# Six more expert dots on TensorE, and pick steps moved from two units to five earlier ones

**Profile.** The page is one execution under the profiler, slowest core; times in us unless marked ns, Lnnn a source line. Parts: engine busy times, 40 slices in busy tenths (PEclk is TensorE's granted clock), DMA queues, the critical chain, the costliest instruction groups (busy, mean ns, idle before and its releaser), DMA issues.

```text
span 2095.9 us, 27844 instructions
## 1 busy us (share of the span) xinstructions
PE 1790.6 (85%) x10780; PEld 1590.0 (76%) x10780; DVE 1551.0 (74%) x2043; ACT 856.1 (41%) x1312; POOL 477.7 (23%) x438
## 2 busy tenths in 40 slices
PE   7999999999999989656655235699999999999995
PEld 6999999999998877555644234588878888888884
DVE  5464444444565449999999999877878888888988
ACT  5444444444443421022222877534334334343342
POOL 0000000010053013453333767012211222212211
PEclk9999999999999999877877555799999999999998
DMA  9555555555467569989999899289999999999995
GB/s 312 158 168 168 168 170 171 171 171 166 143 189 281 191 232 418 422 363 426 392 382 395 336 397 426 96 333 351 393 378 367 392 375 381 381 380 372 369 387 212
DMA packets 293540, 627.82 MB, mean 300 GB/s; under 512 B 10365, under 2 KB 223406, under 8 KB 234959
## 3 DMA queue, kind: packets, MB, share of 16 engines
q0 software_dynamic: 48400, 343.95, 40.9%
q1 hardware_dynamic: 244558, 282.20, 39.5%
q10 hardware_dynamic: 496, 0.58, 0.1%
HBM read 622.45 MB, written 8.44 MB: 301 GB/s over the span
## 4 chain that ended last, share of the span: by engine, by line
PE 66%; DVE 19%; DVEq 5%; issue 4%; DMA 3%; ACT 1%; POOL 1%; another core or an unknown queue 1%; SPq 0%; POOLq 0%; ACTq 0%
PE ps L1761 33%; PE ps L1464 23%; DVE u_ring L1346 10%; DVEq L1301 4%; PE ps L1624 4%; PE ps L1646 2%; DMA u_ring<-in_peer_u,idx_all 2%; DMA v_raw<-in_peer_v 1%; DVE ones_d L1378 1%; DVE ones L1378 1%; PE ps L1569 1%; PE ps L1550 1%; PE ps L1559 0%; DVE pick L1334 0%
## 5 line engine op out<-in xcount | busy, mean ns | idle before, releaser
L1123 DVE TENSOR_TENSOR w_lo<-raw,w_hi 128x2048 fp32r<-128x2048 f32 x112 | 259.1, 2313 | 331.2 <-ACT w_hi L697 331.1
L1464 PE MATMUL ps<-act_hi,w_hi 128*128 128x256 f32 x1536 | 440.3, 287 | 4.9 <-DVE act_lo L1248 2.9
L1464 PE MATMUL ps<-act_hi,w_lo 128*128 128x256 f32 x1536 | 434.6, 283 | 0.0
L1464 PE MATMUL ps<-act_lo,w_hi 128*128 128x256 f32 x1536 | 434.5, 283 | 0.0
L1064 ACT ACTIVATE v_hi<-v_raw 128x2048 fp32r<-128x2048 f32 x128 | 245.3, 1917 | 423.6 <-PE ps L1761 414.9
L1761 PE MATMUL ps<-v_hi,c_hi 128*128 128x512 f32 x1024 | 406.6, 397 | 6.7 <-DVE c_lo L1426 6.7
L1761 PE MATMUL ps<-v_hi,c_lo 128*128 128x512 f32 x1024 | 405.5, 396 | 0.0
L1761 PE MATMUL ps<-v_lo,c_hi 128*128 128x512 f32 x1024 | 403.3, 394 | 0.0
L1346 DVE CUSTOM_DVE_ANT_0 u_ring<-u_ring,ps 128x2048 f32<-128x2048 f32 x159 | 359.8, 2277 | 14.6 <-DMA u_ring<-in_peer_u,idx_all 14.3
L1424 DVE TENSOR_TENSOR v_lo<-v_raw,v_hi 128x2048 fp32r<-128x2048 f32 x128 | 293.7, 2294 | 94.1 <-ACT v_hi L1064 94.0
L697 ACT ACTIVATE w_hi<-raw 128x2048 fp32r<-128x2048 f32 x112 | 214.1, 1911 | 262.5 <-PE ps L1464 217.8
(11 more groups left out here) (225 smaller groups left out, 2095.5 us busy)
## 6 DMA issues: line engine op xcount, KB each, us to landing
v_raw<-in_peer_v SPq DMA_DIRECT2D x128, 1024.0 KB, 7.0
raw<-in_w_in SPq DMA_DIRECT2D x80, 1024.0 KB
raw<-in_w_out SPq DMA_DIRECT2D x16, 1024.0 KB
wq_raw<-in_peer_w_q SPq DMA_DIRECT2D x8, 2048.0 KB, 19.0
raw<-in_w_br_a SPq DMA_DIRECT2D x16, 512.0 KB
bias_by_query<-bias_by_distance POOLq DMA_DIRECT2D x1, 4096.0 KB, 21.1
bias_st<-bias_by_query POOLq DMA_DIRECT2D x16, 256.0 KB, 4.7
raw<-in_w_br_b SPq DMA_DIRECT2D x16, 256.0 KB
```

The source lines that it names most:

```text
L1123: nc.vector.tensor_tensor(w_lo[:, j % NHL], raw[:, j % NRAW], w_hi[:, j % NHL].bitcast(F32), ALU.subtract).then_inc(lo_done, 1)
L1464: last = nc.tensor.matmul(out_ap, w_parts[wp][:, slot, k], act_parts[ap][:, k], start=(k == k0 and m == 0), stop=(k == k1 - 1 and m == 2))
```

**Old kernel.**

| | before |
|---|---|
| median of 3 runs | 2097.63 us (2091.3 to 2100.59) |
| the profiled execution | 2097.23 us, span 2095.9 us |
| PE busy | 1790.6 us (85%) |
| DVE busy | 1551.0 us (74%) |
| ACT busy | 856.1 us (41%) |
| POOL busy | 477.7 us (23%) |
| HBM | 301 GB/s over the span |
| chain that ended last | PE 66%, DVE 19%; of single lines, the dots of VectorE (L1346) 10% |

**Computes.**

```python
s1, i1 = lax.top_k(s[:, :, 0], PEER_TOPK)
s2, i2 = lax.top_k(s[:, :, 1], PEER_TOPK)
cand_s = (s1[..., :, None] + s2[..., None, :]).reshape(n, PEER_HEADS, PEER_TOPK * PEER_TOPK)
cand_i = (i1[..., :, None] * PEER_KEYS + i2[..., None, :]).reshape(n, PEER_HEADS, PEER_TOPK * PEER_TOPK)
top_s, pos = lax.top_k(cand_s, PEER_TOPK)
experts = jnp.take_along_axis(cand_i, pos, axis=-1)
g = jax.nn.softmax(top_s, axis=-1).astype(h.dtype)
...
a = jax.nn.gelu(jnp.einsum("td,thkd->thk", xc, u_tab[ec]))
return jnp.einsum("thk,thkd->td", gc * a, v_tab[ec])
```

**Modification.** TensorE takes 26 dots in place of 20: position 12 is added in units 3 to 6, and positions 9 and 12 of unit 2, of which GpSimd had 12. GpSimd has no dots in unit 2 any more; position 7 there goes to VectorE. The diagonals six positions later may now fall in the next unit, and the steps of the gelu behind a unit move back by two or three positions. The pick steps that units 8 and 9 held shrink from 20 and 16 to 16 and 0, and units 3 to 7 hold 26 each in place of 22.

```diff
-STEPS_BY_UNIT = {0: 13, 1: 16, 2: 20, 8: 20, 9: 16, 10: 0, 11: 0}
+STEPS_BY_UNIT = {0: 13, 1: 16, 2: 20, 8: 16, 9: 0, 10: 0, 11: 0}
...
 def on_pool(u, k):
 
-    return (u == 2 or u >= PH) and k in (2, 7, 12) and (u, k) not in ((2, 2), (11, 12))
+    return u >= PH and k in (2, 7, 12) and (u, k) != (11, 12)
...
 def on_pe(u, k):
 
-    return 3 <= u < PH and k in (0, 3, 6, 9)
+    return 3 <= u < PH and k in (0, 3, 6, 9, 12) and (u, k) != (7, 12) or u == 2 and k in (9, 12)
...
-        count = STEPS_BY_UNIT.get(u, 22)
+        count = STEPS_BY_UNIT.get(u, 26)
...
-                if c > 2:
+                if c == PH:
                     squared(c - 1)
-                if c == PH:
                     tanh_of(c - 1)
                     picks_turned(0)
-            if c != PH and k == 6:
+            if k == 3 and c != PH and c > 2:
+                squared(c - 1)
+            if k == 8 and c != PH:
                 tanh_of(c - 1)
...
-            if k >= 6 and on_pe(c, k - 6):
-                diagonal(c, k - 6)
-            if c > 0 and k == (8 if c == 1 else 0 if c == PH else 5):
+            if on_pe(*EARLY[max(PTOP * c + k - 6, 0)]):
+                diagonal(*EARLY[PTOP * c + k - 6])
+            if c > 0 and k == (8 if c <= 2 else 0 if c == PH else 7):
                 gelu_argument(c - 1)
-            if c > 0 and k == (13 if c == 1 else 1 if c == PH else 10):
+            if c > 0 and k == (13 if c <= 2 else 1 if c == PH else 12):
                 coefficients(c - 1)
```

**Effect.** The edit hardly moved the run time (-0.29%).

The changed kernel takes 2092.09 us (median of 12 runs, 2086.92 to 2095.7), the kernel before 2097.45 us (12 runs, 2091.3 to 2104.78): a ratio of 0.9971, interval 0.9957 to 0.9985. It is faster by 5.4 us, 0.3%. The two profiled executions differ by more, spans of 2095.9 and 2086.7 us; of these 9.2 us only 4.6 lie in the stage of the change.

A forecast was written before the change was run, and what follows sets the result against it. VectorE was taken to bound the stage from about 0.86 to 1.32 ms. Gains of 9.1 + 2.2 - 1.7 = 9.6 us, less 1.5 us lost, gave 8 us gained: 2089.5 us, range 2081 to 2099.

The forecast's parts named there:

- The bound: From about 0.86 to 1.32 ms VectorE bounds the kernel; its dots stood idle 0.2 us in all.
- What the shorter list gains: On VectorE, units three to seven: 9.1 us plus 2.2 us less 1.7 us, 9.6 us gained.
- four dots of 2.28 us: One dot leaves VectorE in each of the fourth to seventh units: 9.1 us gained.
- a collision with GpSimd in the third unit: GpSimd's two dots leave the third unit; VectorE's index shift falls from 2.37 to 0.18 us: about 2.2 us gained.
- six diagonals: Six short diagonals of 0.28 us are added to VectorE: 1.7 us lost.
- What the moved pick steps cost: The ninth and tenth units ask for gathers faster, 39 us a unit at 427 GB/s: 1.5 us lost.
- rows that had landed ahead: Ninth and tenth units: rows already in the ring of eight slots cover most of the gathers' shortfall.
- The price of the steps: The 20 moved pick steps keep their price on VectorE, 0.69 us each as an estimate: 14 us.
- The rows behind the forecast: Pick steps move from units with transfers at 425 to 427 GB/s to units with room on average.
- The way to the other side: Gathers bound the tenth and eleventh units, 39 us against 31: up to 16 us back, about 2104 us; slower 0.07.

**Why the forecast held, and which of its terms did not.**

The forecast was 2089.5 us, 8 us gained, in a range of 2081 to 2099; measured were 2092.1 us, 5.4 us gained. Where the kernel was bound and which way each term would go was right. Two terms were mis-sized, and their errors cancelled in part: by the traces of the stage 14.6 us were gained where 9.6 had been counted, and 10.0 us given back where 1.5 had been. That the time came within 3 us of the forecast is in part luck.

The main cause of the outcome is the tenth unit of the stage. Emptied of VectorE's pick steps, it ran at the pace of the transfers, 427 GB/s from end to end: of the 11.6 us of VectorE's work that left it only 2.4 us were saved.

**The bound.** The forecast said that VectorE's list sets the length of this stage. Before, its dots had 0.2 us of idle time ahead of them, and with the dots moved alone, the pick steps left where they were, the units that lost a dot each took 40.5 to 41.8 us in place of 43.2 to 43.9, and the kernel 2084.9 us in place of 2096.6. This was right.

**What the shorter list gains.** The forecast summed 9.1 us for four dots of 2.28 us, 2.2 us for a collision with GpSimd in the third unit, less 1.7 us for six diagonals: 9.6 us. Measured with the pick steps left in place were 11.7 us. The term that was most too small is the third unit: it fell by 4.8 us, from 50.3 to 45.6 us, where 2.2 had been counted, because a wait of 2.32 us for ScalarE's scores and a second slow instruction of VectorE (0.73 us in place of 0.16) went with the collision. The unit changed alone made the kernel 4.8 us faster. The fourth to seventh units gave more than counted too, 10.2 us by the trace where four dots less four diagonals come to 8.0; VectorE's waits for the products of its diagonals, 2.4 us before, were gone there.

**What the moved pick steps cost.** The forecast gave 1.5 us for this, on the ground that rows that had landed ahead would cover most of the shortfall in the ninth and tenth units. This step failed by size. The price of the steps was near: 14 us by estimate, 12.8 us measured in the units they moved to. What their removal saved was not. The tenth unit (unit 9, the units counted from 0) lost all its 16 pick steps; VectorE's work in it fell from 43.45 to 31.85 us, and VectorE then waited 10.4 us there for gathers, with the transfers at 427 GB/s throughout. The moved pick steps alone made the kernel 10.3 us slower; in the trace 6.8 us of that lie in units 3 to 9, and 2.4 us in a longer wait for ScalarE in unit 2, which is not shown to come from them. Beside the moved dots they cost 7.2 us by the medians (2092.1 against 2084.9; the two kernels were timed against separate runs of the kernel before) and 10.0 us in the stage (436.80 against 426.80). This is the main reason why the change brings 5.4 us and not some 12. With half the bytes for the gathers of that unit and nothing else changed, the unit took 32.75 us in place of 42.80 and the kernel 2083.3 us.

**What the moved steps let in.** Not all the bytes of that unit are gathers. Two loads of rows of `v_tab`, for the sum that follows, start when the last pick step is done. In the kernel before they start at 1232.9 us, with unit 10; with the pick steps gone from unit 9 they start at 1186.8 us, with unit 9, in which VectorE waits for gathers. From the transfers of the changed kernel between 1180 and 1235 us (packets, MB, share; then count, KB each, median us to landing):

```profile
q1 hardware_dynamic: 288, 2.10, 9.0%
...
v_raw<-in_peer_v SPq DMA_DIRECT2D x2, 1024.0 KB, 11.8
```

Unit 9 moves 18.3 MB in all, 16.2 MB of gathers and these 2.1 MB. At 427 GB/s the two loads are 4.9 us of its 42.8, as an estimate. No run held them back, so how much of the 10.4 us of waiting is theirs stays open; half the bytes of the gathers, with the loads left in place, ended nearly all of it. The forecast did not count them.

**The rows behind the forecast.** It had the steps move from units whose transfers ran at 425 to 427 GB/s to units with room. The windows that it read lie elsewhere: those of 426 and 425 GB/s in units 10 and 11, and that of 427 in units 3 and 4, to which steps moved. In the kernel before, the transfers of units 8 and 9, which lost the steps, ran at 315 and 384 GB/s, and those of units 3 to 7 at 379 to 424.

**Why the landed rows did not cover it.** The ring has eight slots, but it was not full of landed rows as the tenth unit began. In the unit ahead of it the transfers ran at only 289 GB/s, with a share of 0.77, while the engines took the unit's 16 dots (in the kernel before 315 GB/s, 0.80). The third dot of VectorE in unit 9 already waited 2.56 us. The forecast counted on rows in the ring without a look at the rate in the unit ahead, which the trace of the kernel before also shows. In numbers: 40.46 us at 289 GB/s are 11.7 MB, while the 16 positions of a unit use 16.8 MB. The pause lies early in unit 8. GpSimd's timeline and the windows of the changed kernel there:

```profile
1148.79 1.42 POOL L641 DMA_INDIRECT u_ring<-in_peer_u,idx_all  x1 [4.92 <-DVE early_dots L1347]
1152.63 0.95 POOL L641 DMA_INDIRECT u_ring<-in_peer_u,idx_all  x1 [2.41 <-DVE early_dots L1347]
1156.03 4.98 POOL L650 TENSOR_TENSOR u_ring<-u_ring,h 128x512 f32<-128x512 f32 x4 [2.45 <-DVE early_dots L1347]
1161.14 0.98 POOL L641 DMA_INDIRECT u_ring<-in_peer_u,idx_all  x1
```

```profile
1155.00:1160.00 5.00, 0.57 (x3) 0.60 (x4) 5.00 (x5) 4.93 (x15) 3.98 (x4) 0.50 0.42 177
1160.00:1165.00 5.00, 1.97 (x9) 1.67 (x9) 4.75 (x19) 4.97 (x13) 3.95 (x5) 0.50 0.47 151
```

Between 1143.9 and 1161.1 us GpSimd started only two gathers: it waited 9.8 us in all for dots of VectorE and then took 5.0 us for a product, and the next gathers stand behind that product in its order. So the ring ran down in unit 8 while GpSimd was held, and at the transfers' rate it did not fill again in unit 9. The kernel before has the same pause (221 GB/s in the first 20.5 us of the unit, 202 in the changed kernel), but with the pick steps between them no dot of its unit 9 waited for a gather. That the pause drained the ring is read from these rows; no run filled the ring there to test it.

**The way to the other side.** The forecast named gathers that bound the tenth and eleventh units as the strongest way to be slower, up to 16 us given back, and 2104 us. The tenth unit did so, the eleventh did not: its dots and one-hots kept VectorE busy for 42.55 of 42.63 us. By the traces the moved steps gave back 10.0 us of the 14.6 that the dots had gained in the stage, so the kernel stayed faster.

**A ceiling.** The transfers' rate of unit 9 was 427 GB/s in two kernels, with and without the moved dots, and in unit 10 it was 427 GB/s with the whole change and 426 with half the bytes in unit 9. The Trainium skill, "DMA: Bandwidth & Descriptors", section "Bandwidth", has 425 GB/s for its largest load into SBUF by one core; this case's rows agree with it. By the measured 427 GB/s a unit's 16.8 MB take 39.3 us, and the 18.3 MB that moved in unit 9 take 42.8, its length. So a unit in which VectorE needs less than its bytes do waits for the transfers, as soon as the ring is empty.

**What to carry to other kernels.**

Work that is moved from one stretch to another costs about the same in the new place, but what leaves the old place is saved only down to that stretch's next limit. So take each stretch by itself: here 16.8 MB at 427 GB/s put 39 us under a unit once the ring was empty, 2.1 MB of other loads made it 43, and a unit cut from 43 to 32 us of VectorE's work paid back 2.4 us. Ask also what was waiting for the moved work: here the two loads came forward into the very unit that was short of transfers. A ring of buffers covers a shortfall only by what lies in it at that moment, and that is read from the rate of the stretch ahead, not from the number of slots.

**What the runs showed of the hardware.**

A VectorE instruction of 16 elements a partition took 2.37 us when it began inside a product on GpSimd, and 0.18 us in the changed kernel, which has no product there; it ended 0.04 us after the product's end. A step of 128x512 elements took 2.82 us in the same way, and 0.69 us elsewhere, while a dot that began inside a product took its usual 2.28 us. The gathers, 1 MB each with 8 KB a row, reached 427 GB/s by themselves over 42.6 us (unit 10 of the changed kernel); with two direct loads among them the rate was the same 427 GB/s, in unit 9 of two kernels. With six more dots on TensorE, TensorE's granted clock in units 3 to 6 was 0.85 to 0.92 as a mean between its two levels (0.5 is 1.2 GHz, 1.0 is 2.4 GHz) where it had been 0.77 to 0.82, with 31 to 36 us of work a unit in place of 26 to 28; VectorE's 2.4 us of waits for the products of its diagonals were gone.
